# A hybrid pooling and state-space layer on eight cores: pooling product, own states, gate and one modulation half reordered, and one group moved from GpSimd to VectorE

### Which function is being tuned?

```python
def _layer(x, cvec, p, rows, h0):
    sh1, sc1, g1, sh2, sc2, g2 = _adaln(cvec, p["w_ada"], p["b_ada"])   # silu(c) @ w_ada + b, in 6 parts
    h = _rmsnorm(x, p["norm_mix"]) * (1 + sc1) + sh1
    proj = jnp.dot(h, p["w_in"])
    pool_out = _pool_mixer(proj[..., :D_POOL], p["pool_w"], p["pool_scale"], rows)
    ssm_out, finals = _ssm_mixer(proj[..., D_POOL:], p, h0)   # 32 groups, 64 complex states, both directions
    mix = jnp.dot(jnp.concatenate([pool_out, ssm_out], axis=-1), p["w_out"])
    x = x + g1 * mix.astype(x.dtype)
    h = _rmsnorm(x, p["norm_mlp"]) * (1 + sc2) + sh2
    f = jnp.square(jax.nn.relu(jnp.dot(h, p["w_mlp1"])))
    x = x + g2 * jnp.dot(f, p["w_mlp2"]).astype(x.dtype)
    return x, finals
...
    y = jax.nn.gelu(y.reshape(bsz, n, D_SSM))                  # the end of _ssm_mixer
    out = y * jax.nn.sigmoid(jnp.dot(y, p["ssm_w_glu"].astype(F32)))
```

### Which lines change?

GpSimd folds 13 groups (slices of six and seven) and VectorE 19 (slices of ten and nine). GpSimd no longer makes the low part of the gate's weights; VectorE makes it, after its copy of the own states. The memset that both copies wait for waits for the last kernel bank's products and no longer for the spreading DMAs. Kernel banks 2 and 3 are computed after all states, modulation half 7 in the middle of the states (after the 25th), halves 8 and 9 between and after those banks, and half 10 ahead of the local product and no longer after the output projection. In the weight stream the two units of half 10 move ahead of the second output unit; the units of half 11 follow the third MLP unit as before. Kernel banks 2 and 3 and the gate's split parts get other places in a tile region that is dead by then. ScalarE scales the pooling product after its copy of the own states, and splits the second output unit after GELU. The two matmuls that keep_clock issued are left out.

```diff
-FIRST_POOL, FIRST_ADA3, FIRST_GLU, FIRST_ADA5, N_UNITS = 12, 14, 22, 30, 63
+FIRST_POOL, FIRST_ADA3, FIRST_GLU, FIRST_ADA10, FIRST_ADA11, N_UNITS = 12, 14, 22, 24, 32, 63
...
 LO_DVE = 1280
-G_DVE = 18
+G_DVE = 19
 G_ORDER = list(range(G_DVE, G)) + list(range(G_DVE // 2, G_DVE)) + list(range(G_DVE // 2))
...
           ((2, 6), (2, 7)), (), ())
-ADA_STATES = {8: 6}
+ADA_STATES = {8: 6, 24: 7}
 CTX_AT = 2
-N_SHARED = G - G_DVE + G_DVE // 2
-EARLY_UNITS = ((FIRST_ADA3 + 6, FIRST_ADA3 + 7), (FIRST_GLU,), (FIRST_GLU + 1,))
-KERNELS_AT = (N_SHARED - 1, N_SHARED + 2, N_SHARED + 5)
+N_SHARED = G - G_DVE // 2
+EARLY_UNITS = ((FIRST_GLU, FIRST_GLU + 1), (FIRST_ADA10, FIRST_ADA10 + 1), ())
+KERNELS_AT = (N_SHARED - 1, N_SHARED + 2)
 RHO = NR + 4
...
     HLL = [at(f"w_lo{i}", [P, UNIT], R_A + (16 * i + 8) * KBYTE, F32R) for i in range(HL_RING)]
-    GLH, GLL = (at(f"w_glu_{n}", [P, UNIT], R_C + 13824 + 8 * KBYTE * i, F32R) for i, n in enumerate(("hi", "lo")))
+    GLH, GLL = (at(f"w_glu_{n}", [P, UNIT], R_C + 16 * KBYTE + 8 * KBYTE * i, F32R) for i, n in enumerate(("hi", "lo")))
...
     K01 = at("kernels01", [SP, G // 2, 15, SP], R_C + 9 * KBYTE)
-    KK = [K01[:, 0:8], K01[:, 8:16]] + [at(f"kernels{b}", [SP, G // 4, 15, SP], R_C + 9 * KBYTE + 7680 * (b % 3))[:] for b in (2, 3)]
+    KK = [K01[:, 0:8], K01[:, 8:16]] + [at(f"kernels{b}", [SP, G // 4, 15, SP], R_C + (24 * KBYTE if b == 2 else 0))[:] for b in (2, 3)]
...
-        if w == W_GLU:
-            eng.wait_ge(s.w_lo_g, w + 1)
-        else:
-            eng.wait_ge(s.w_lo_v, w if w > W_GLU else w + 1)
+        eng.wait_ge(s.w_lo_v, w + 1)
...
         for j in range(L):
-            eng.dma_start(LOC[j * SP:(j + 1) * SP, first:first + n, :], kv[:, :, (L - 1 - j) * SP:(L - 1 - j) * SP + P]).then_inc(s.loc if part else s.loc0, 16)
+            eng.dma_start(LOC[j * SP:(j + 1) * SP, first:first + n, :], kv[:, :, (L - 1 - j) * SP:(L - 1 - j) * SP + P]).then_inc((s.loc0, s.loc1, s.loc2)[part], 16)
...
         sp.dma_start(PWS[:].rearrange("p i d -> p (i d)"), pool_w[:]).then_inc(s.pw_in, 16)
+        for n in range(FIRST_ADA3 + 6, FIRST_ADA3 + 8):
+            load_unit(n)
         for part in range(3):
...
                 load_unit(n)
-        for n in range(EARLY_UNITS[-1][-1] + 1, N_UNITS):
-            if n == FIRST_GLU + RING:
+        for n in range(FIRST_ADA10 + 2, N_UNITS):
+            if n == FIRST_ADA10 + RING:
                 sp.wait_ge(s.fin, 1)
...
         scan_rows(GP, own, lambda i: AR[i][:, own], lambda i: AI[i][:, :, own], tmps, post, settled, s.scan_g)
-        gp.wait_ge(s.loc0, 16 * L)
-        gp.wait_ge(s.loc, 16 * 2 * L)
+        gp.wait_ge(s.kk_mm, 4)
         GP.memset(HF[:, 0:G * 2 * 19].rearrange("p (g r) -> p g r", r=19)[:, :, 2], 0.0).then_inc(s.hf_pad, 1)
-        split_lo(W_GLU)
...
                 act.wait_ge(s.loc0, 16 * L)
-                act.wait_ge(s.loc, 16 * 2 * L)
             elif W_OUT <= w < W_OUT + HL_RING:
...
             act.wait_ge(s.kk_mm, b + 1)
-            if b == 3:
-                act.wait_ge(s.loc0, 16 * L)
             for jj in range(4):
...
+        kernels_out(2)
+        ada_out(8)
         kernels_out(3)
-        for h in range(7, 10):
-            ada_out(h)
-        act.wait_ge(s.pm_mm, 1)
-        for i in range(4):
-            S.activation(MIX[:, i, 0:OWN], pooled_out(i), ACT.Copy, scale=VEC[:, V_PS + i:V_PS + i + 1]).then_inc(s.mix_hi, 1)
+        ada_out(9)
         split_hi(W_GLU)
...
         own_states(0, lambda out, src: S.activation(out, src, ACT.Copy).then_inc(s.hf, 1))
+        act.wait_ge(s.pm_mm, 1)
+        act.wait_ge(s.loc2, 16 * L)
+        for i in range(4):
+            S.activation(MIX[:, i, 0:OWN], pooled_out(i), ACT.Copy, scale=VEC[:, V_PS + i:V_PS + i + 1]).then_inc(s.mix_hi, 1)
         split_hi(W_OUT)
-        split_hi(W_OUT + 1)
+        ada_out(10)
         act.wait_ge(s.y2_mm, 1)
...
         preload(ACT.Sigmoid)
+        split_hi(W_OUT + 1)
         split_hi(W_OUT + 2)
...
         S.activation(RS[0][:], PS[:, 6, 0:OWN], ACT.Sqrt, bias=EPSB[:], scale=1.0 / D).then_inc(s.root2, 1)
-        ada_out(10)
         for i in range(2):
...
         for i, gs in enumerate((slice(G_DVE // 2, G_DVE), slice(0, G_DVE // 2))):
-            states_taken(dve, n_gp + (i + 1) * G_DVE // 2)
+            states_taken(dve, G if i else N_SHARED)
             if i == 1:
...
         own_states(1, lambda out, src: V.tensor_copy(out, src).then_inc(s.hf_b, 1))
-        dve.wait_ge(s.mix_hi, 4)
-        late_mods(6, 9)
-        dve.wait_ge(s.mods, 10)
-        scale_of(1, SC2, V_MLP)
+        dve.wait_ge(s.loc1, 16 * L)
+        split_lo(W_GLU)
         split_lo(W_OUT)
...
             stt(MIX[:, i, OWN:HL], pooled_out(i), VEC[:, V_PS + i:V_PS + i + 1], MIX[:, i, 0:OWN].bitcast(F32), ALU.mult, ALU.subtract).then_inc(s.mix_lo, 1)
-        split_lo(W_OUT + 1)
+        late_mods(6, 10)
+        dve.wait_ge(s.mods, 11)
+        scale_of(1, SC2, V_MLP)
...
         tt(YS[:, :, OWN:HL], YT[:], YS[:, :, 0:OWN].bitcast(F32), ALU.subtract).then_inc(s.y_lo, 1)
+        split_lo(W_OUT + 1)
         split_lo(W_OUT + 2)
...
             if i == 3:
-                late_mods(10, 11)
+                late_mods(11, 11)
             pair_sum(n)
...
+            if n - 3 in ADA_STATES:
+                ada_turn(ADA_STATES[n - 3])
+        kernel_bank(2)
+        ada_half(8)
         kernel_bank(3)
+        ada_turn(8)
+        ada_half(9)
+        ada_turn(9)
         states_taken(pe, G)
-        ada_turn(6)
-        for h in range(7, 10):
-            ada_half(h)
-            ada_turn(h)
         pe.wait_ge(s.pw_in, 16)
...
         last.then_inc(s.pm_mm, 1)
-        def keep_clock(n):
-            pe.wait_ge(s.ada_row, 10)
-            for _ in range(n):
-                mm(PS[:, 4, :], ONES[:], CC[:, 0].rearrange("p g c -> p (g c)"), start=True, stop=True)
+        ada_half(10)
         pe.wait_ge(s.kk, 16)
         pe.wait_ge(s.loc0, 16 * L)
-        pe.wait_ge(s.loc, 16 * 2 * L)
+        pe.wait_ge(s.loc1, 16 * L)
+        pe.wait_ge(s.loc2, 16 * L)
         def y_out_of(a, t):
...
         last.then_inc(s.loc_mm, 1)
-        keep_clock(2)
         pe.wait_ge(s.hf, 3)
...
         last.then_inc(s.y2_mm, 1)
+        ada_turn(10)
         pe.wait_ge(s.y2, 1)
-        pe.wait_ge(s.mods, 10)
         for j in range(L):
...
         pe.wait_ge(s.mix_lo, 4)
+        pe.wait_ge(s.mods, 11)
         out_products(PAIR_OUT, 0, KB // 2)
...
         sums_1(3).then_inc(s.n2_mm, 1)
-        ada_half(10)
-        ada_turn(10)
         ada_half(11)
...
     up = blocks(w1)
-    units = ada[:12] + halves(0) + ada[12:20] + [_by_rows(w_glu)] + blocks(w_out) + up[:3] + ada[20:] + up[3:] + down
+    out = blocks(w_out)
+    units = ada[:12] + halves(0) + ada[12:20] + [_by_rows(w_glu)] + out[:1] + ada[20:22] + out[1:] + up[:3] + ada[22:] + up[3:] + down
     return np.stack(units), np.stack(halves(HALF))
```

More of the change, by code:

```diff
@@ L213, in build @@
     n_gp = G - G_DVE
-    TG = [at(f"fold_g{i}", [P, L // 2, n_gp // 2, RHO], o_sq + 2240 * i) for i in range(3)]
-    TG.append(at("fold_g3", [P, L // 2, n_gp // 2, RHO], R_A + 5120))
+    n_tg = (n_gp + 1) // 2
+    TG = [at(f"fold_g{i}", [P, L // 2, n_tg, RHO], o_sq + 2240 * i) for i in range(3)]
+    TG.append(at("fold_g3", [P, L // 2, n_tg, RHO], R_A + 5120))
     LOT = [at(f"lo_sum{i}", [P, 2, OWN], o_sq + 1152 * i) for i in range(2)]
@@ L234, in build @@
              "pj_mm", "p2", "pp_mm", "pp", "ctx_mm", "ctx_pp", "ctx_pool_mm", "pl", "pl_ctx",  "ut_mm", "uf", "uf_wrap", "pc_in", "uc_mm", "u_ctx", "s_mm", "s_ev", "s_evb",
-             "a_pow", "high_pow", "fold_g", "scan", "scan_g", "fin", "fin_g", "fin_out", "hf", "hf_b", "hf_pad", "bfw", "dd", "kk_mm", "kk", "loc0", "loc", "loc_mm", "preloaded", "y2_mm", "y2", "yt_mm", "yt",
+             "a_pow", "high_pow", "fold_g", "scan", "scan_g", "fin", "fin_g", "fin_out", "hf", "hf_b", "hf_pad", "bfw", "dd", "kk_mm", "kk", "loc0", "loc1", "loc2", "loc_mm", "preloaded", "y2_mm", "y2", "yt_mm", "yt",
              "y_hi", "y_lo", "pm_mm", "mix_hi", "mix_lo", "g_mm", "g_lot", "g_sum", "sig", "glu", "x1", "x1_sq", "n2_mm", "root2", "rinv2",
@@ L245, in weight_of @@
     def weight_of(n):
-        return n - FIRST_GLU + W_GLU - (4 if n >= FIRST_ADA5 else 0)
+        return n - FIRST_GLU + W_GLU - (2 if n > FIRST_ADA10 else 0) - (2 if n > FIRST_ADA11 else 0)
     def is_pool(n):
@@ L251, in is_ada @@
     def is_ada(n):
-        return n < FIRST_GLU and not is_pool(n) or FIRST_ADA5 <= n < FIRST_ADA5 + 4
+        return n < FIRST_GLU and not is_pool(n) or n in (FIRST_ADA10, FIRST_ADA10 + 1, FIRST_ADA11, FIRST_ADA11 + 1)
     def ada_index(n):
-        return n if n < FIRST_POOL else n - 2 if n < FIRST_GLU else n - 10
+        return n if n < FIRST_POOL else n - 2 if n < FIRST_GLU else n - 4 if n < FIRST_ADA11 else n - 10
     def ada_unit_of(u):
-        return u if u < FIRST_POOL else u + 2 if u < 20 else u + 10
```

(7 more changed lines are left out.)

### What does the profiler show before the change?

The page is one execution under the profiler, slowest core; times in us unless marked ns, Lnnn a source line. Parts: engine busy times, 40 slices in busy tenths (PEclk is TensorE's granted clock), DMA queues, the critical chain, the costliest instruction groups (busy, mean ns, idle before and its releaser), DMA issues.

```text
span 405.9 us, 8017 instructions; the slowest of 8 cores (398.8 to 405.9 us)
## 1 busy us (share of the span) xinstructions
PE 327.6 (81%) x3220; PEld 290.7 (72%) x3220; DVE 296.6 (73%) x568; ACT 188.3 (46%) x325; POOL 151.0 (37%) x191
## 2 busy tenths in 40 slices
PE   1245959698998989997553888689999998999992
PEld 1134834487885868986542788589999998999992
DVE  4837994589695595996995669918998986666824
ACT  4023144456632523694242757325757663645411
POOL 0019497679998423999997000000000000000000
PEclk9999968699999998997676999889999999999998
DMA  7999855898700205507996824796777867677201
GB/s 199 307 333 350 281 143 169 274 322 285 261 1 11 43 5 230 211 12 100 304 250 242 295 111 163 247 356 227 266 280 242 295 244 276 213 262 267 90 0 58
DMA packets 22740, 83.44 MB, mean 206 GB/s; under 512 B 6960, under 2 KB 11184, under 8 KB 14384
## 3 DMA queue, kind: packets, MB, share of 16 engines
q1 hardware_dynamic: 21952, 82.79, 61.8%
q10 hardware_dynamic: 752, 0.15, 0.2%
HBM read 79.95 MB, written 0.62 MB: 198 GB/s over the span
## 4 chain that ended last, share of the span: by engine, by line
PE 50%; DVE 18%; POOL 15%; ACT 6%; issue 6%; DMA 3%; DVEq 0%; ACTq 0%; POOLq 0%
PE psum L1608 23%; PE psum L1609 8%; PE psum L1362 3%; PE psum L1486 3%; POOL states L409 2%; POOL states L412 2%; DVE w_lo L1120 2%; POOL fold_g L403 2%; POOL fold_g L404 2%; DMA raw<-stream 2%; PE psum L1452 2%; PE psum L1383 2%; DVE psum L1083 1%; PE psum L1385 1%; PE psum L1384 1%
## 5 line engine op out<-in xcount | busy, mean ns | idle before, releaser
L1120 DVE TENSOR_TENSOR w_lo<-raw,w_hi 128x2048 fp32r<-128x2048 f32 x36 | 82.5, 2290 | 27.2 <-ACT w_hi L766 27.2
L766 ACT ACTIVATE w_hi<-raw 128x2048 fp32r<-128x2048 f32 x36 | 68.7, 1911 | 24.2 <-PE psum L1609 20.5
L1608 PE MATMUL psum<-hidden,w_hi 128*128 128x288 f32 x256 | 63.5, 342 | 1.4 <-DVE hidden L1309 1.4
L1608 PE MATMUL psum<-h_mlp,w_hi 128*128 128x288 f32 x256 | 64.2, 346 | 0.0
L1609 PE MATMUL psum<-h_mlp,w_lo 128*128 128x144 f32 x256 | 59.2, 231 | 0.0
L1609 PE MATMUL psum<-hidden,w_lo 128*128 128x144 f32 x256 | 58.8, 230 | 0.0
L1362 PE MATMUL psum<-raw,cond 128*32 128x128 f32 x768 | 32.8, 339 | 25.7 <-DMA raw<-stream 13.4
L1609 PEld LDWEIGHTS psum<-h_mlp,w_lo 128*128 128x128 f32 x256 | 49.7, 194 | 0.0
L1608 PEld LDWEIGHTS psum<-hidden,w_hi 128*128 128x128 f32 x256 | 48.3, 189 | 1.6 <-DVE hidden L1309 1.6
L1609 PEld LDWEIGHTS psum<-hidden,w_lo 128*128 128x128 f32 x256 | 49.1, 192 | 0.0
L1608 PEld LDWEIGHTS psum<-h_mlp,w_hi 128*128 128x128 f32 x256 | 48.8, 191 | 0.4 <-issue 0.4
(11 more groups left out here) (299 smaller groups left out, 707.6 us busy)
## 6 DMA issues: line engine op xcount, KB each, us to landing
raw<-stream SPq DMA_DIRECT2D x63, 1024.0 KB, 6.4
x<-x_tiles SPq DMA_DIRECT2D x9, 512.0 KB, 13.1
x_by_token<-x_rows SPq DMA_DIRECT2D x9, 512.0 KB, 11.9
raw_in<-w_in_ssm SPq DMA_DIRECT2D x2, 1024.0 KB, 21.3
local<-kernels SPq DMA_DIRECT2D x8, 128.0 KB, 5.0
local<-kernels SPq DMA_DIRECT2D x16, 64.0 KB, 4.8
x_own_sb<-x_own SPq DMA_DIRECT2D x1, 576.0 KB, 8.4
y_out<-h_mlp_full SPq DMA_DIRECT2D x2, 288.0 KB, 2.1
```

The source lines that it names most:

```text
L766: S.activation(split_bufs(w)[0], raw_of(w)[:], ACT.Copy).then_inc(s.w_hi, 1)
L1120: tt(lo[:, c], raw_of(w)[:, c], hi[:, c].bitcast(F32), ALU.subtract).then_inc(s.w_lo_v, 1)
L1608: mm(o[:, 0:HL], hi[:, c], rows[:, k, :], start=(first and k == k0), stop=(last and k == k1 - 1), skip_group_check=True)
```

### How fast was the old version?

| | |
|---|---|
| time before, median of 2 runs | 420.53 us (410.58 to 430.48) |
| the profiled execution's own time | 407.71 us |
| its span, slowest core (core 0) | 405.9 us (all cores 398.8 to 405.9) |
| granted TensorE clock, mean of each core | 0.915 to 0.948 |
| low part of one unit on VectorE (L1120), mean | 2.29 us |
| high part of one unit on ScalarE (L766), mean | 1.91 us |

### What was expected?

Where the change acts, GpSimd was taken as the bound. An own-state product some 8 us earlier, less 2 us given back, left 6; about 3 before the MLP made 9 us off 409: 400 us, range 394 to 410.

### What happened to the run time?

Faster: a run takes 1.1% less time than it did.

| | before | changed |
|---|---|---|
| time, median of the runs | 409.56 us (26 runs, lowest 406.32) | 404.69 us (27 runs, lowest 402.29) |
| ratio of changed to before, 95% interval | | 0.9891 (0.9867 to 0.9915) |
| the profiled execution's own time | 407.71 us | 403.4 us |
| its span, slowest core | 405.9 us (core 0) | 401.6 us (core 6) |

The changed kernel is 1.1% faster, about 4.5 us of 409.56 (409.56 x 0.0109); 9 us were forecast.

What follows compares the result with a forecast made beforehand.

Steps and rivals of the forecast that it cites:

- the sum: The predicted gains added up, from the own states to the MLP: 9 us off 409 us.
- GpSimd a group lighter, 4 to 4.5 us: At GpSimd's slices and scan: one group fewer in the first slice was to save 4 to 4.5 us.
- VectorE's copy freed of GpSimd's low part of the gate's weights, 3.6 us: At VectorE's copy of the backward states: without GpSimd's low part, about 1.3 us instead of 4.93, saving 3.6 us.
- The own-state product should start some 8 us earlier: At TensorE's own-state product: lighter GpSimd and freed VectorE copy together were to start it some 8 us earlier.
- the strongest way to the other side: GELU to MLP: TensorE starved of weights, clock low, second output unit late; 10 us more, time 410 us or above.
- the first two steps: Before the own-state product: GpSimd's group removed, 4 to 4.5 us, and VectorE's copy freed, 3.6 us.
- 2 us given back to the second output unit's split behind GELU: At the gate: ScalarE's split behind GELU (1.91 us), VectorE's low parts following, was to cost some 2 us, leaving 6.
- TensorE's wait for modulation half 11 before the MLP, about 3 us: Before the MLP: the 6.83 us wait for half 11's last unit falls away; second norm limits, about 3 us earlier.
- The rest kept it: From the MLP's start to the end: TensorE is the limit, and the gain of 9 us should stay.

### Why was the prediction half right?

9 us were forecast and 4.5 measured, 0.9891 (0.9867 to 0.9915) of the time before. Half of the forecast gain is missing because the own-state product has a second input, the local product, which the same change delayed by 5.4 us, and because TensorE lost more time at the gate and behind it than was counted. What was gained hangs on the move of modulation half 10: with everything of the change but that move, the kernel took 1.0029 (0.9988 to 1.0071) of the time before. That the time lies inside the forecast range of 394 to 410 us is no merit of the sum: two terms that it lacked, 1.7 us gained and 1.5 us lost, cancelled by luck.

**GpSimd a group lighter, 4 to 4.5 us: right in the sum.** From the first state product, its scan was over 4.3 us earlier (67.5 to 63.2 us). The slice of six took 19.2 us instead of 21.6, so 2.4 and not a seventh (3 us); it began 1.4 us earlier where nearly 1 was counted, and the scan was 0.5 us shorter. With the group given back, and all else as changed, the scan was over 3.8 us later on cores 0 to 3 (67.0 us). VectorE's own scan became the later one by about 1 us: its last copy started 2.3 us after GpSimd's memset, and 1.1 us with 18 groups.

**VectorE's copy freed of GpSimd's low part of the gate's weights, 3.6 us: right in kind.** The copy of the backward states took 0.69 us where it took 4.8, and the stage from GpSimd's memset to the last copy shrank by 2.8 us. With the low part given back to GpSimd the copy was held up again until GpSimd was done. The Trainium skill says in "SBUF — State Buffer", section "SBUF: two separate sides", that VectorE and GpSimd share a port pair under "an exclusive lock, not a bandwidth split", for a VectorE instruction in a two-port mode, or with two inputs in SBUF beside a GpSimd instruction that reads SBUF. The trace agrees: the copy waited out a 4.54 us instruction, while scan steps with one input in PSUM kept their 0.42 to 0.44 us beside it.

**"The own-state product should start some 8 us earlier": this step failed.** It started 3.0 us earlier. VectorE's last copy started 7.1 us earlier (and with ScalarE's copies, now the last to end, the states were ready 6.5 us earlier), but the sum took the states for the product's only late input. The other one, the local product, had started 11.3 us ahead of it before. In the changed kernel the local product came 5.4 us later (66.7 instead of 61.3 us) and the own-state product started right behind it, 4.7 us after VectorE's last copy. The local product waits for the last spread of the kernel banks. That spread began to be issued 2.9 us later, 2.0 of them because the states before it were done later; and it stood in the DMA queue behind two 1 MB units instead of one, took 7.4 to 9.9 us to issue instead of 5.6 to 6.3, and 11.3 us from its first issue to its last landing instead of 8.7. With half 10's two units loaded behind that spread and half 10 computed behind the own-state product, this took 7.6 us, the local product came at 61.9 us and the own-state product 3.5 us earlier. With other units in their place and half 10 off TensorE the local product came only 0.8 us earlier than in the changed kernel. So about half of the 5.4 us is the queue and half the later start of the spread, and half 10's work on TensorE is 0.8 us at most. The Trainium skill, "DMA: Bandwidth & Descriptors", section "Queues, rings and completion order", says that each DMA engine takes the descriptors of a ring in order. The trace agrees: on the profiled core the first transfer of that spread landed together with the second unit issued ahead of it (64.9 and 65.0 us after the first state product), 9.2 us after its own issue. The prediction had named late units as the strongest way to the other side, but for the second output unit, not for the spreads, and had left them out of the sum. Because the product had this other last input, neither of the first two steps was worth anything by itself: with the gate's low part back on GpSimd the own-state product started at the same 70.1 us, and with the group back on GpSimd at 70.4 us (cores 0 to 3).

**What the sum lacked on the good side.** Before, TensorE waited 4.3 to 6.3 us for the states ahead of the own-state product, and the latter's 128 matmuls took 5.3 us from first to last (4.7 to 6.1 over the cores) at a granted clock of 0.56 to 0.73; started right behind the local product they took 3.6 at 0.80 to 1.00. So the low part of y came 4.5 us earlier, not 3.0. The filler matmuls that the change leaves out, named in the prediction as a danger to the clock, were not missed here: the clock of this product was higher without them.

**2 us given back to the second output unit's split behind GELU: right, but not all.** From the low part of y to the gate's first sum it took 7.8 us instead of 5.7. Meanwhile TensorE stood still for 3.3 us instead of 1.2, and the second output unit's products behind that ran at a granted clock of 0.50 to 0.68 instead of 1.00; the stage to the second norm was 1.5 us longer at the median. It was 1.1 us longer on the four cores at 0.67 or 0.68 and 1.8 to 2.6 us on the four at 0.50 to 0.52, and all of it lay ahead of the first sum of the output projection. This had no term. With the third output unit's split moved behind the gate TensorE's wait there was 1.1 us, the clock 1.00 on every core, and the two stages were 2.2 and 0.7 us shorter.

**TensorE's wait for modulation half 11 before the MLP, about 3 us: right.** From the last low part of the normed rows to the first squared ReLU it took 6.7 us instead of 9.7, and the wait for the stream (6.83 us before) was gone. With half 10 put back the stage took 10.5 us with a wait of 6.62. This is where the gain was made: ahead of it, at the second norm's reciprocal, only 1.0 us of the 4.5 at the low part of y was left. In the kernel before, the last unit of half 11 is loaded after the last low part in front of the MLP, and without the move it still is. Then the low part of y came 5.2 us earlier than before and the second norm's reciprocal 2.0 us, most of the loss again between the two; against the wait 1.5 of these 2.0 us were lost, and 0.5 was left at the first squared ReLU.

**The rest kept it:** from the first squared ReLU to the end it took 127.8 and 127.7 us.

So of 7.1 us at VectorE's last copy 4.2 went into the wait for the local product, 2.1 into the gate and 1.5 into the output projection; 1.7 came back in the own-state product and 3.0 before the MLP. The gain is 4.0 us by these medians, 3.1 by the median of whole cores, 4.5 by the ratio. With both give-backs moved, half 10 behind the local product's spread and the third output unit's split behind the gate, the stretch from the first state product to the last norm's reciprocal took 243.7 us where it took 249.2 changed and 252.3 before.

### What carries over to other kernels?

When a change brings one input of a join forward (a step that waits for several inputs), look up when the other inputs come, and how much later the same change makes them: the slack of the second-latest input caps the gain, and a moved transfer can spend it. Issue small transfers that TensorE waits for ahead of bulk loads in the same queue: here the last eight took 7.6, 8.7 and 11.3 us from first issue to last landing with no, one and two 1 MB units right ahead of them. And follow a gain through every later stage that the change touches before counting it: without half 10's move 5.2 us at the low part of y had shrunk to 2.0 at the second norm and to 0.5 at the MLP.

### What did the runs show of the hardware beyond that?

- Eight spreading transfers take long to issue even with little ahead of them: 9.0 to 9.3 us for the first eight of the changed kernel, of 128 KB each. The last eight, of 64 KB each, took 5.0 to 5.2 us straight behind the eight before them, 5.6 to 6.3 behind one 1 MB unit and 7.4 to 9.9 behind two.
- The same 128 matmuls of the own-state product took 4.7 us at a granted clock of 0.73, 6.1 at 0.56 and 3.4 at 1.00. On the profiled core of the changed kernel they took 5.8 at 1.00, because TensorE stood still for 2.2 us in their midst, waiting for nothing that the profile shows.
